# Identity matmuls in six layer norms: 34 per norm become 58, and their places move

**Trace summary.** One profiled execution on the slowest core, in us unless ns is written; L12 is line 12 of the kernel. 1 busy time (PEld: TensorE's weight loads), 2 busy tenths in 40 slices (PEclk: granted clock), 3 DMA queues, 4 the chain that ended last, 5 costly groups with the idle time before them and its releaser, 6 DMA issues.

```text
span 3095.8 us, 54114 instructions
## 1 busy us (share of the span) xinstructions
PE 2965.3 (96%) x22655; PEld 2791.6 (90%) x22655; DVE 2024.3 (65%) x3062; ACT 1250.9 (40%) x1881; POOL 209.1 (7%) x342
## 2 busy tenths in 40 slices
PE   8999999999996999998898899999999999999998
PEld 7898987999995999997797799999989888899998
DVE  4555555858567856767886486857655554685766
ACT  3332342535344634443343153534523333263543
POOL 0102111000000000011011100000020111000000
PEclk9999999999997999998998899999999999999998
DMA  6344443233331333332122323333344534333332
GB/s 156 130 127 160 127 133 128 80 103 103 96 93 38 89 96 109 91 98 59 49 75 77 129 70 103 102 99 94 106 145 125 162 127 148 107 85 96 109 95 64
DMA packets 492948, 323.77 MB, mean 105 GB/s; under 512 B 29723, under 2 KB 469275, under 8 KB 492698
## 3 DMA queue, kind: packets, MB, share of 16 engines
q1 hardware_dynamic: 465906, 230.14, 26.7%
q0 software_dynamic: 26800, 90.18, 8.3%
HBM read 275.90 MB, written 44.82 MB: 104 GB/s over the span
## 4 chain that ended last, share of the span: by engine, by line
PE 89%; DVE 6%; ACT 2%; issue 2%; DMA 0%; POOL 0%; DVEq 0%; SPq 0%; ACTq 0%; POOLq 0%
PE ps L550 46%; PE ps L2899 8%; PE ps L2900 8%; PE ps L2901 8%; PE ps L2357 3%; PE ps L581 2%; PE ps L600 2%; PE ps L601 2%; PE ps L602 2%; PE ps L2490 2%; PE ps L2480 1%; DVE wf L2269 1%; PE ps L2995 1%; DVE wf L2319 1%; ACT w_h L521 1%
## 5 line engine op out<-in xcount | busy, mean ns | idle before, releaser
L550 PE MATMUL ps<-rr,w_h 128*128 128x260 f32 x3776 | 610.1, 284 | 1.0 <-DVE rr L2083 1.0
L527 DVE TENSOR_TENSOR w_l<-w_raw,w_h 128x1024 fp32r<-128x1024 f32 (+2 forms) x312 | 336.8, 1080 | 390.2 <-ACT w_h L521 385.6
L550 PEld LDWEIGHTS ps<-rr,w_h 128*128 128x128 f32 x3776 | 519.3, 189 | 7.7 <-issue 5.6
L521 ACT ACTIVATE w_h<-w_raw 128x1024 fp32r<-128x1024 f32 (+2 forms) x312 | 293.2, 940 | 503.3 <-PE ps L550 473.0
L550 PE MATMUL ps<-x_h,w_h 128*128 128x260 f32 x2128 | 442.4, 289 | 3.4 <-ACT wf L1148 2.2
L550 PE MATMUL ps<-x_h,w_l 128*128 128x260 f32 x2128 | 429.9, 284 | 0.0
L550 PE MATMUL ps<-x_l,w_h 128*128 128x260 f32 x2128 | 429.4, 283 | 0.0
L550 PE MATMUL ps<-rr,w_l 128*128 128x260 f32 x1888 | 381.4, 284 | 0.0
L2899 PE MATMUL ps<-x_h,w_h 128*128 128x260 f32 x1280 | 362.0, 283 | 2.3 <-DVE w_l L2121 2.3
L2900 PE MATMUL ps<-x_l,w_h 128*128 128x260 f32 x1280 | 361.4, 282 | 0.0
L2901 PE MATMUL ps<-x_h,w_l 128*128 128x260 f32 x1280 | 361.0, 282 | 0.0
(11 more groups left out here) (349 smaller groups left out, 5027.6 us busy)
## 6 DMA issues: line engine op xcount, KB each, us to landing
w_raw<-in_ffn_w_in SPq DMA_DIRECT2D x176, 512.0 KB, 4.1
w_raw<-in_ret_w_in SPq DMA_DIRECT2D x96, 512.0 KB, 3.9
out<-wf POOLq DMA_DIRECT2D x72, 512.0 KB, 3.5
wf<-in_state_ret POOLq DMA_DIRECT2D x64, 512.0 KB, 5.3
w_raw<-in_ffn_w_out SPq DMA_DIRECT2D x64, 512.0 KB, 4.3
w_raw<-in_ret_w_out SPq DMA_DIRECT2D x64, 256.0 KB, 2.9
w_raw<-in_dsa_w_in SPq DMA_DIRECT2D x27, 512.0 KB, 3.9
w_raw<-in_ffn_w_out SPq DMA_DIRECT2D x32, 384.0 KB, 3.8
```

The lines of the kernel that those rows point to most:

```text
L521: C.activation(whole(stage, k, home(w_h, stage, i, k, n)[:, 0:m]), landed(stage, k, n, m), ACT.Copy).then_inc(S["w_hi"], 1)
L527: V.tensor_tensor(whole(stage, k, home(w_l, stage, i, k, n)[:, 0:m]), landed(stage, k, n, m), whole(stage, k, home(w_h, stage, i, k, n)[:, ...
L550: mm = M.matmul(ps[:, 2 * (n % 2) + b, 0:HALF], lhs[:, c, :], rhs[:, c, cols], start=(c == 0 and term == 0), stop=(c == cs - 1 and term == 2))
```

**Starting point.**

| what | value |
|---|---|
| time, median of 3 runs | 3095.76 us (3090.34 to 3097.11) |
| time of the profiled execution | 3097.47 us |
| its span, first to last instruction | 3095.8 us |
| mean granted clock of TensorE | 0.974 of full speed |
| busy: TensorE (PE) | 2965.3 us, 96% |
| busy: VectorE (DVE) / ScalarE (ACT) | 2024.3 us, 65% / 1250.9 us, 40% |
| identity matmuls (L2967) | 204, 34 in each of six norms |

**Computes.**

```python
def layer_norm(x, g, b):
    mu = jnp.mean(xf, axis=-1, keepdims=True)
    var = jnp.mean(jnp.square(xf - mu), axis=-1, keepdims=True)
    return (xf - mu) * lax.rsqrt(var + LN_EPS) * g + b
...
for i in range(DEPTH):
    ...
    xp = deepnorm_residual(xp, hp, ln_g[i, 0], ln_b[i, 0])
    xs = deepnorm_residual(xs, hs, ln_g[i, 0], ln_b[i, 0])
    xp = deepnorm_residual(xp, swiglu(xp, ffn_w_in[i], ffn_w_out[i]), ln_g[i, 1], ln_b[i, 1])
    xs = deepnorm_residual(xs, swiglu(xs, ffn_w_in[i], ffn_w_out[i]), ln_g[i, 1], ln_b[i, 1])
```

**Patch.** In the six norms with `hold`, the 11 identity matmuls behind the last product become 20. Four new ones stand between the mean (L2978) and the one-column statistics. The 10 behind the statistics become 12, and these 12 are issued inside the loop over the two statistics, so that they come twice: once between the `sum_s` and the `sum_q` statistic, and once behind the latter. The 13 behind the broadcast become 10. Per norm 34 become 58 (20 + 4 + 12 + 12 + 10). Nothing else is changed; the lists of VectorE, ScalarE and SyncE are the same.

```diff
                 pe.wait_ge(*at("z_add", -1))
                 if held:
-                    hold(11)
+                    hold(20)
                 pe.wait_ge(*at("sum_s", 0))
                 for b, cols in enumerate(prompt_halves()):
                     mm = M.matmul(ps[:, 4 + b, 0:HALF], avg[:], sum_s[:, cols], start=True, stop=True)
                 mm.then_inc(S["stat"], 1)
+                if held:
+                    hold(4)
                 for n, (total, name) in enumerate(((sum_s, "sum_s"), (sum_q, "sum_q"))):
                     pe.wait_ge(*at(name, 0))
                     for t in range(QT + 1):
...
                     mm.then_inc(S["stat"], 1)
-                if held:
-                    hold(10)
+                    if held:
+                        hold(12)
                 pe.wait_ge(*at("ln_rs", 1))
...
                 mm.then_inc(S["ln_b"], 1)
                 if held:
-                    hold(13)
+                    hold(10)
```

**Effect.** Change in run time: +0.21%.

| | before | with the change |
|---|---|---|
| time, median of 12 runs each | 3097.16 us (3090.34 to 3101.68) | 3104.20 us (3099.62 to 3106.04) |
| ratio to before, 95% interval | | 1.0021 (1.0014 to 1.0029) |
| span of the profiled execution | 3095.8 us | 3102.4 us |
| mean granted clock of TensorE | 0.974 | 0.977 |

The account below looks back on a forecast made before the run. TensorE was taken to bound the kernel, with 89% of the span. 3097.47 + 3.8 (to the broadcast's ends) + 2.0 (falls in the waits) = 3103.2 us, 3101.5 on the median's scale; range 3094.5 to 3107.0.

Parts of the forecast that it names:

- two terms: Six norms: +3.8 us up to the broadcast's end, +2.0 us behind it from clock falls in the wait for `x_h`.
- The clock holds in the statistics: One-column statistics: clock stays at 2.4 GHz, since no group of five stands without twelve identities behind it.
- first rival: One-column statistics: the clock falls there all the same; one such norm gives 3103.9 us, six 3115.9; chance 0.16.
- The second statistic is late and VectorE waits about 1.2 us for it: Ahead of L2284: VectorE waits about 1.2 us for TensorE, where its row shows no wait before.
- the last rival: Ahead of the broadcast: the second statistic's delay is hidden, all norms gain as norm0a does, 3088.8 us; chance 0.06.
- 8.15 us from the mean to the broadcast's end: TensorE's list at 2.4 GHz: 6.75 us from the mean's first matmul to the broadcast, plus 1.4 for the broadcast.
- A warm clock in the broadcast repays 1.0 to 1.3 us: Broadcast at full clock takes 1.4 us, repaying 1.0 to 1.3; the sixteen identities ahead of the second statistic take 2.1.
- Four of six waits fall, 1.0 us each: Wait for `x_h` behind the broadcast: clock falls in four of six norms, two more than before, +2.0 us.
- The rival with all six falls: Wait for `x_h`: clock falls in all six norms, two more than forecast, 3103.5 us on the median's scale; chance 0.12.
- The point of a fall isn't fixed by the program: TensorE's clock: norms 2a and 1b, with the same list, fell 7.3 and 4.5 us behind their first identity.

**Why the prediction was right, and where it was off.**

The forecast was 3101.5 us, 5.7 above the median of the three runs of before; measured are 3104.2, 7.0 above before. The range held it. The likeliest outcome was no change up to 0.2% (0.55, against 0.39 for slower): the ratio 1.0021 lies just beyond that, with its interval (1.0014 to 1.0029) on both sides of the bound.

The mechanism was right in both its parts, but that the sum came so near is luck. Its two terms were 3.8 and 2.0; the profiles show 2.0 and 8.05, and 3.5 us came back in stages that no step spoke of.

- *The clock holds in the statistics* (forecast), or falls there (first rival): it held in all six norms, in two profiles. Right. The reason given for it, that no group of five one-column matmuls stands without twelve identities behind it, is not borne out: without the inner sixteen it held in three of six too, and with 20 in front and undivided statistics it held through them in all six. Nor had it always fallen in the statistics before: in norm2a it fell behind the ten identities and a wait of 1.09 us, at 1803.0.
- *The second statistic is late and VectorE waits about 1.2 us for it*: 1.15. Right, and the last rival, by which that delay is hidden, falls with it.
- *8.15 us from the mean to the broadcast's end*: 7.84 in 1b, 2a and 2b. The broadcast was right (1.40). The mis-sized term is the mean: its 0.98 us was read where an idle stretch stood ahead of it and the one-column matmuls behind it. With the list dense ahead of it and the same matmuls behind, it is 1359.97 - 1359.09 = 0.88 us (the run without the inner sixteen); with the identities behind it, 1362.51 - 1361.83 = 0.68. So this part came to +2.0 and not +3.8.
- *A warm clock in the broadcast repays 1.0 to 1.3 us*: that holds for 1a, 1b and 2a. By the prediction's own rows it is 0.85 in 0a, 0.5 in 2b and 0.3 in 3a; its sum by norm has these right.
- *Four of six waits fall, 1.0 us each*: this step failed in its size. Five fell, and a fall costs 1.6 to 2.6 us, since the low clock lasted 6.8 us where the earlier trace rows show 3.4 for norm2b, and in norm1b began 4.3 us behind the broadcast's end and not 5.8. The term is +8.05 and not +2.0. The rival with all six falls was no nearer in count, and had the same price of 1.0; its 3103.5 lay nearer to the time than the forecast did.
- *The point of a fall isn't fixed by the program*: for the changed list it came in the same five norms in both profiles; with 13 behind the broadcast the same list fell in two norms once and in three the other time. Two profiles each don't settle it.

The Trainium skill, page TensorE: Matmul & The Clock Gate, section on HAM oscillation, puts the falls down to idle gaps between bursts. In the wait for `x_h` the runs agree in part: with its gaps filled, none of six fell, and that was worth 9 us. But the gaps are short here, about 1.3 us at most, where that section's example waits 3 to 5 us for a DMA; and norm2b of the change passed at the full clock in both profiles with gaps of 1.29, 0.62 and 0.83 us of its own. In the statistics of the kernel before the runs don't agree: norm1b fell there with a single gap of 0.21 us, while TensorE went through one-column matmuls. So gaps are not the whole cause, and what else decides stays open.

**What to carry to other kernels.**

A filler in an in-order list costs what work costs unless the list would stand still there: place it by the consumer's slack (here 8 to 12 ahead of the broadcast, and 8, 4 and 5 between chunks), and count each one that stands ahead of a result for which another engine waits. Keeping the clock up in one place can move its fall to the next thin place, as it did here; look at the granted clock along the whole way to the dense part before counting the gain. Price a fall by where it ends: what counts is how much of the low stretch lies over work that nothing else holds up.

**What the runs showed that was not expected.**

- A low stretch lasts 3.4 us behind some norms and 6.8 behind others, with TensorE busy for most of it in both (2.92 of 3.4 us, 6.24 of 6.80 above). What decides was not settled.
- In norm1b of the kernel before the clock fell while TensorE was busy, going through one-column matmuls. With 20 identities ahead of the mean, which ended 3 us before the statistics did, and none among them, it held to the broadcast's end in three of six norms.
- Either of two edits takes the whole loss of the change back: the identities in the wait, with the path as it was, or the path without the inner identities, with five falls as before. Both together beat the kernel before (0.9977).
- The changed kernel's runs lie close together (11 of 12 between 3103.34 and 3106.04) where those of before spread over 11 us. With the falls in the same five norms in both profiles, this fits a list that falls the same way each time; it was not tested further.
